# Layer 1's time steps from 32 stationary weight columns in four column groups

## What was changed

The time steps are computed in two pieces. Behind the projection of block 0, eight products with the 32 columns of `dtw` stationary and 256 tokens moving go to four column groups of one bank, two chunks of 128 channels to each group. VectorE copies the bank to `s5_tmp`. Behind the projection of block 1, for each half of the tokens one product of `s5_tmp` with `pick` (four identities of 32 x 32 on top of each other) sums the four parts and turns them to tokens by heads. `pick` gets 32 columns instead of 8 and is made before the time steps; the router, which already worked in this way, uses its first 8 columns. Some semaphores are merged: the router's four into one, and the counter for the tails of `inv_cnt` on GpSimd into `consts`, for which GpSimd waits once ahead of its loop.

```diff
@@ -156,7 +156,7 @@
         dtw = sb("dtw", [P, KC, HEADS])
         rw = sb("rw", [P, KC, NE])
         rwg = cT[:, :, 0:NE]
-        pick = sb("pick", [P, NE])
+        pick = sb("pick", [P, HEADS])
         bro = sb("bro", [P, 3 * HEADS + NE])
         hd = sb("hd", [P, 6, NB, HEADS])
         rt = sb("rt", [P, 6, NB, NE])
...
@@ -564,10 +564,11 @@
             c.inc(g.iota(slot_iota[:, :], [[1, P]], base=0, channel_multiplier=0,
                          allow_small_or_imprecise_dtypes=True), "consts")
             for i, win in enumerate(POOL_WINDOWS):
-                c.inc(g.memset(inv_cnt[:, i, 16:TOK], 1.0 / win), "inv_tail")
+                c.inc(g.memset(inv_cnt[:, i, 16:TOK], 1.0 / win), "consts")
             c.inc(g.memset(ct, 0.0), "s5_zero")
             c.inc(g.memset(bx, 0.0), "s5_zero")
 
+            pool.wait_ge(s["consts"], c.n["consts"])
             for i, win in enumerate(POOL_WINDOWS):
                 b = band[:, i]
                 c.then(g.memset(b, 1.0), "consts")
...
@@ -1157,6 +1157,10 @@
             mods(2 * NADA - 2, 2 * NADA)
 
             dve.wait_ge(s["l1_in"], 96)
+            dve.wait_ge(s["consts"], 2)
+            c.inc(v.tensor_reduce(pick[:, :], ident.rearrange("p (j r) -> p r j", j=4), AX.X, ALU.add), "dt_taken")
+            dve.wait_ge(s["dt_part"], 1)
+            c.inc(v.tensor_copy(s5_tmp[:, :], ps[3][:, 0:TOK]), "dt_taken")
             dve.wait_ge(s["dt_mm"], 1)
             dt_bias = bro[:, 0:HEADS].unsqueeze(1).broadcast_to([P, NB, HEADS])
             c.then(tt(hd[:, DA], bank(6, NB, HEADS), dt_bias, ALU.add), step)
...
@@ -1187,8 +1191,6 @@
 
 
             scale_cols(4, MODS1, mod[:, 1, 4], norm_col(1, 2))
-            dve.wait_ge(s["consts"], 2)
-            c.inc(v.tensor_reduce(pick[:, :], ident.rearrange("p (j r) -> p r j", j=4)[:, 0:NE, :], AX.X, ALU.add), "rwg_ready")
             c.inc(tt(rwg, rw[:, :, :], gs[:, :].unsqueeze(2).broadcast_to([P, KC, NE]), ALU.mult), "rwg_ready")
             r_bias = bro[:, 3 * HEADS:3 * HEADS + NE]
...
@@ -1755,10 +1757,16 @@
                 ins.then_inc(s["xbc_mm"], 1)
                 if n == 0:
                     pe.wait_ge(s["l1_in"], 96)
+                    for kc in range(KC):
+                        j = kc % 4
+                        ins = mm(ps[3][32 * j:32 * j + 32, 0:TOK], dtw[:, kc, :], hT[:, kc], start=kc < 4, stop=kc >= 4)
+                    ins.then_inc(s["dt_part"], 1)
+                if n == 1:
                     pe.wait_ge(s["ada_copied"], NADA + 2)
+                    pe.wait_ge(s["dt_taken"], 2)
                     for b in range(NB):
-                        ins = chain(ps[6][:, HEADS * b:HEADS * b + HEADS],
-                                    [(hT[:, kc, P * b:P * b + P], dtw[:, kc, :]) for kc in range(KC)])
+                        ins = mm(ps[6][:, HEADS * b:HEADS * b + HEADS], s5_tmp[:, P * b:P * b + P], pick[:, :],
+                                 start=True, stop=True)
                     ins.then_inc(s["dt_mm"], 1)
                 if n % 4 == 3:
                     pe.wait_ge(s["xbc_mm"], n + 1)
```

More of the change, by code:

```diff
@@ L305, in hybrid_trunk @@
             ada_copied ada_turned ada_summed mod_ready inv_ready band_ready
-            step_exp step_ready mag_ready inv_tail turn_ready turn_sin tab_ready tab_sin s5_zero bx_ready b_turned bt_ready c_turned ct_ready
+            step_exp step_ready mag_ready turn_ready turn_sin tab_ready tab_sin s5_zero bx_ready b_turned bt_ready c_turned ct_ready
             xn_ready turned hT_low hT_high gs_ready u_mm u_ready pool_mm pool_in_ready pool_out_mm pool_out
@@ L309, in hybrid_trunk @@
             sq_done rg_ready root_in root_done xroot_done out_mm x_ready dve_step             f_mm f_silu f_act
-            dt_mm dt_pre act_step dt_ln a_exp da_ready cs_mm cs_exp ncs_ready
+            dt_part dt_taken dt_mm dt_pre act_step dt_ln a_exp da_ready cs_mm cs_exp ncs_ready
             xbc_mm conv_done silu_done xs_turned xs_ready b_turned1 btok_ready z_mm z_silu
             cs_saved dec_min dec_exp cb_mm cbm_ready m_ready xw_ready xdt_ready y1_mm st_mm st_ready y_ready
-            y_turned yT1_a yT1_b rwg_ready bias_mm bias_taken part_mm part_taken logit_mm rt_pre rt_exp
-            mask_ready pos_mm cnt_ready turns_ready acc_zero slots_zero slots_ready hot_ready gather_mm hg_low hg_ready gT_mm gT_ready
+            y_turned yT1_a yT1_b rwg_ready route_mm route_taken rt_pre rt_exp
+            mask_ready cnt_ready turns_ready acc_zero slots_zero slots_ready hot_ready gather_mm hg_low hg_ready gT_mm gT_ready
             e_silu e_act e_turned actT_ready y_low y_high scat_mm acc_done
@@ L578, in _ @@
                 pool.wait_ge(s["inv_ready"], 1)
-                pool.wait_ge(s["inv_tail"], 4)
                 c.then(g.tensor_tensor(b, b, inv_cnt[:, i:i + 1].broadcast_to([P, NB, TOK]), ALU.mult), "band_ready")
@@ L614, in _ @@
             g.memset(y_sb, 0.0)
-            pool.wait_ge(s["part_mm"], 1)
+            pool.wait_ge(s["route_mm"], 2)
             g.memset(acc, 0.0).then_inc(s["acc_zero"], 1)
@@ L1020, in residual @@
                 if n == 3:
-                    dve.wait_ge(s["bias_mm"], 1)
-                    c.inc(tt(r_bias, r_bias, ps[5][:, 0:NE], ALU.add), "bias_taken")
+                    dve.wait_ge(s["route_mm"], 1)
+                    c.inc(tt(r_bias, r_bias, ps[5][:, 0:NE], ALU.add), "route_taken")
                 dve.wait_ge(s["x_ready"], 2 * n)
@@ L1264, in _ @@
             c.then(v.reciprocal(rst[:, 0:2], stat[:, 2:4]), step)
-            dve.wait_ge(s["part_mm"], 1)
-            c.inc(v.tensor_copy(s5_tmp[:, :], ps[4][:, 0:TOK]), "part_taken")
-            dve.wait_ge(s["logit_mm"], 1)
+            dve.wait_ge(s["route_mm"], 2)
+            c.inc(v.tensor_copy(s5_tmp[:, :], ps[4][:, 0:TOK]), "route_taken")
+            dve.wait_ge(s["route_mm"], 3)
             for b in range(NB):
@@ L1288, in _ @@
             c.then(tt(rt[:, GATE], rt[:, GATE], rst[:, 8:10].unsqueeze(2).broadcast_to([P, NB, NE]), ALU.mult), step)
-            dve.wait_ge(s["pos_mm"], 1)
+            dve.wait_ge(s["route_mm"], 4)
             c.then(stt(rt[:, POS], bank(1, NB, NE), 999.0, rt[:, SEL], ALU.add, ALU.mult), step)
@@ L1870, in _ @@
             pe.wait_ge(s["yT1_b"], 8)
-            pe.wait_ge(s["rwg_ready"], 2)
+            pe.wait_ge(s["rwg_ready"], 1)
             for b in range(NB):
@@ L1878, in _ @@
                     chain(ps[5][:, 0:NE], [(mod[:, 1, 3, kc:kc + 1].broadcast_to([P, P]), rw[:, kc, :]) for kc in range(KC)])\
-                        .then_inc(s["bias_mm"], 1)
+                        .then_inc(s["route_mm"], 1)
                     stay_warm(WARM_ROUTE, 4)
@@ L1882, in _ @@
             stay_warm(WARM_ROUTE, 6)
-            pe.wait_ge(s["bias_taken"], 1)
+            pe.wait_ge(s["route_taken"], 1)
             for i, kc in enumerate((0, 4, 1, 5, 2, 6, 3, 7)):
@@ L1887, in _ @@
                 ins = mm(ps[4][32 * j:32 * j + 32, 0:TOK], cT[:, kc, :], hT2[:, kc], start=i < 4, stop=i >= 4)
-            ins.then_inc(s["part_mm"], 1)
+            ins.then_inc(s["route_mm"], 1)
             stay_warm(WARM_PART, 3)
-            pe.wait_ge(s["part_taken"], 1)
+            pe.wait_ge(s["route_taken"], 2)
             for b in range(NB):
-                ins = mm(ps[5][:, NE * b:NE * b + NE], s5_tmp[:, P * b:P * b + P], pick[:, :], start=True, stop=True)
-            ins.then_inc(s["logit_mm"], 1)
+                ins = mm(ps[5][:, NE * b:NE * b + NE], s5_tmp[:, P * b:P * b + P], pick[:, 0:NE], start=True, stop=True)
+            ins.then_inc(s["route_mm"], 1)
             stay_warm(WARM_LOGIT, 3)
@@ L1898, in _ @@
             chain(ps[1][:, NE:2 * NE], [(tri[:, :], sel[:, 1]), (ones[:, :], sel[:, 0])])
-            chain(ps[1][:, 2 * NE:3 * NE], [(ones[:, :], sel[:, 0]), (ones[:, :], sel[:, 1])]).then_inc(s["pos_mm"], 1)
+            chain(ps[1][:, 2 * NE:3 * NE], [(ones[:, :], sel[:, 0]), (ones[:, :], sel[:, 1])]).then_inc(s["route_mm"], 1)
             def gather(n, k, between=lambda: None):
```

## The computation

```python
proj = h @ w_in                       # (256, 1024) @ (1024, 6176)
z, xbc, dt_raw = split(proj)          # 2048, 4096 and 32 columns
xbc = silu(causal_conv4(xbc) + conv_b)
dt = softplus(dt_raw + dt_bias)       # (256, 32): the time steps
a = -exp(a_log)
cs = cumsum(dt * a) in chunks of 64
y = ssd_scan(xs, dt, a, bm, cm) + d_skip * xs
```

## Baseline

| | before |
|---|---|
| time, median of 3 runs | 1552.39 us (1552.3 to 1553.26) |
| time of the profiled execution | 1550.02 us |
| its span | 1548.3 us |
| TensorE matmuls busy | 1498.4 us, 97% of the span |
| TensorE weight loads busy | 855.2 us, 55% |
| VectorE busy | 412.4 us, 27% |
| ScalarE busy | 212.1 us, 14% |
| GpSimd busy | 82.9 us, 5% |
| mean granted TensorE clock | 0.997 |
| share of TensorE in the chain that ended last | 89% |

### Its profile

How to read it: one execution, slowest core, us unless ns; L and a number is a source line. 1 busy time by engine, 2 the same in 40 slices (tenths; PEclk the granted TensorE clock), 3 DMA queues, 4 the chain that set the end, 5 groups by cost and what they waited for, 6 DMA issues and landing times.

```text
span 1548.3 us, 23307 instructions
## 1 busy us (share of the span) xinstructions
PE 1498.4 (97%) x10049; PEld 855.2 (55%) x10050; DVE 412.4 (27%) x902; ACT 212.1 (14%) x412; POOL 82.9 (5%) x105
## 2 busy tenths in 40 slices
PE   8999999999999999999998899999999999999997
PEld 6644787777588855554342333443456734567533
DVE  6792442221255556232020110010110010200202
ACT  3331200000321154220000000000000010000001
POOL 5260000000000012000000000000000000000000
PEclk9999999999999999999999999999999999999999
DMA  9777676765645425658999999989999999999995
GB/s 334 254 261 285 223 266 224 270 217 190 231 178 217 135 97 204 252 230 335 406 411 407 410 412 409 409 307 409 409 411 406 409 413 407 411 411 405 410 397 222
DMA packets 160935, 491.36 MB, mean 317 GB/s; under 512 B 16368, under 2 KB 19376, under 8 KB 148528
## 3 DMA queue, kind: packets, MB, share of 16 engines
q1 hardware_dynamic: 153024, 482.52, 80.6%
q10 hardware_dynamic: 7792, 7.14, 1.6%
HBM read 488.54 MB, written 1.09 MB: 316 GB/s over the span
## 4 chain that ended last, share of the span: by engine, by line
PE 89%; DMA 6%; DVE 2%; issue 1%; SPq 1%; ACT 0%; POOL 0%; DVEq 0%
PE bank L1962 28%; PE bank L1451 23%; PE bank L2001 14%; PE bank L1684 5%; PE bank L1793 4%; DMA arena<-in_moe_w_down 3%; PE bank L1858 3%; PE bank L1925 2%; PE bank L1954 2%; DMA ring<-in_mix_w_in 1%; PE bank L1982 1%; PE bank L1476 1%; SPq L474 1%; PE bank L1808 1%; DMA ring<-in_ada_w 1%
## 5 line engine op out<-in xcount | busy, mean ns | idle before, releaser
L1962 PE MATMUL bank<-ring,arena 128*32 128x256 f32 (+2 forms) x3336 | 390.6, 449 | 9.9 <-issue 6.6
L1962 PEld LDWEIGHTS bank<-ring,arena 128*32 128x32 f32 (+1 forms) x3336 | 168.0, 122 | 215.1 <-issue 155.5
L1451 PE MATMUL bank<-arena,ring 128*128 128x256 f32 x1264 | 279.4, 380 | 1.3 <-ACT arena L759 1.0
L1451 PEld LDWEIGHTS bank<-arena,ring 128*128 128x128 f32 x1264 | 237.4, 190 | 33.5 <-ACT arena L759 1.5
L1376 DVE TENSOR_TENSOR arena<-arena,bank 128x512 f32<-128x512 f32 (+2 forms) x42 | 24.3, 597 | 560.1 <-PE bank L1962 511.1
L2001 PE MATMUL bank<-arena 128*32 128x256 f32 (+1 forms) x1368 | 161.5, 459 | 3.0 <-DMA arena<-in_moe_w_down 3.0
L2001 PEld LDWEIGHTS bank<-arena 128*32 128x32 f32 (+1 forms) x1368 | 63.1, 120 | 92.8 <-issue 67.7
L910 ACT ACTIVATE arena<-bank 128x512 f32<-128x512 f32 (+2 forms) x42 | 21.0, 525 | 609.2 <-PE bank L1982 521.6
L2001 PE MATMUL bank<-ring,arena 128*32 128x256 f32 (+1 forms) x760 | 90.7, 458 | 2.2 <-DMA ring<-in_moe_w_down 2.2
L1962 PE MATMUL bank<-arena 128*32 128x256 f32 (+1 forms) x760 | 91.9, 458 | 0.0
L1684 PE MATMUL bank<-ring,arena 128*128 128x512 f32 x176 | 76.7, 594 | 1.5 <-PE bank L1451 1.5
(11 more groups left out here) (307 smaller groups left out, 1136.1 us busy)
## 6 DMA issues: line engine op xcount, KB each, us to landing
ring<-in_moe_w_gate SPq DMA_DIRECT2D x96, 1024.0 KB, 19.8
ring<-in_moe_w_up SPq DMA_DIRECT2D x88, 1024.0 KB, 18.4
arena<-in_moe_w_down SPq DMA_DIRECT2D x72, 1024.0 KB, 18.4
ring<-in_ada_w SPq DMA_DIRECT2D x24, 2048.0 KB, 9.5
ring<-in_moe_w_down SPq DMA_DIRECT2D x40, 1024.0 KB, 14.8
ring<-in_m_w_in SPq DMA_DIRECT2D x12, 2048.0 KB, 8.4
arena<-in_moe_w_up SPq DMA_DIRECT2D x24, 1024.0 KB, 18.6
arena<-in_moe_w_gate SPq DMA_DIRECT2D x16, 1024.0 KB, 18.6
```

The lines of the kernel that those rows point to most:

```text
L1451: ins = mm(out_, l, r, start=i == 0, stop=i == len(pairs) - 1, **kw)
L1962: ins = mm(ps[base + b // per][m * h:m * h + m, w * (b % per):w * (b % per) + w], hcur3[:, kc, m * b:m * b + m], sl[:, kc - half * rows, w ...
```

## On the chip

About level: a run takes 0.39% more time than it did.

| | before | after |
|---|---|---|
| time, median of 5 runs | 1552.39 us (1551.99 to 1554.1) | 1561.23 us (1559.73 to 1561.9) |
| time of the profiled execution | 1550.02 us | 1561.9 us |
| its span | 1548.3 us | 1560.2 us |
| mean granted TensorE clock | 0.997 | 0.991 |
| code-load transfers (queue q8) | 88 | 89 |

The ratio after to before is 1.0039, 95% interval 1.0027 to 1.0052: slower by 6 us by the ratio and by 9 us between the medians, where 0.5 us was forecast. The two profiled executions are 11.9 us apart. One run of a kernel further down, of nine, took 2750.55 us at a mean clock of 0.652; it is a slow run and counts in no ratio.

The account below looks back on a forecast made before the run. TensorE was taken as the bound around the change, by projection chains of 3.46 us; 1.7 us saved became a 2.3 us wait, so 1552.4 + 0.5 = 1552.9 us, range 1550.8 to 1554.4.

Parts of the forecast that it names:

- TensorE saves 1.7 us of work in the mixer: Mixer time steps: two short pieces of about 1.3 and 0.5 us of issue replace about 3.5 us, saving 1.7 us.
- VectorE begins 1.7 us later, and the saving becomes a wait of 2.3 us for the first SiLU: Mixer, behind block 1's projection: VectorE starts at about 425.7 instead of 424.00; TensorE waits 2.3 us for block 0's SiLU.
- The turn comes 0.5 us later than before: Mixer, block 0's transposition on TensorE: at about 431.2 instead of 430.72, 0.5 us later.
- From then on TensorE is slower per block than VectorE, so the shift stays constant: Behind block 0's turn: the 0.5 us delay carries unchanged to the end, 1552.4 + 0.5 = 1552.9 us.
- The other edits move no work of any weight: Edits besides the time steps' two pieces: no work of any weight moved, no time added to the forecast.
- The rival, by which the wait drops the clock and the next chain runs at half rate: Mixer, behind the 2.3 us gap: 3.46 us chain at half rate, 1556.4 us; chance of slower by over 0.2%: 0.08.
- The argument against the rival: Earlier profile: a stretch with 1.64 us idle in 6 showed a granted clock of 1.00, so no clock drop expected.

## Review

### Why the prediction missed

**The main cause is where the experts' code lies, which the prediction left out.** The change makes TensorE's program 24 instructions shorter ahead of the experts (six float32 products of four instructions each). At the jump into expert 2 TensorE then stops twice, 2.84 and 4.87 us, where it stopped once, 2.85 us. Between the two stops it runs one matmul instruction, and in the second it waits for no semaphore, weights or engine that the profile shows. A transfer of the code-load queue begins inside each stop (at 880 to 881 us and at 885 to 886), and the stop ends behind it, at 882.68 and 888.16; the clock stands at 0.51 behind the second. 6.8 us are lost there in the profiled pair, of 11.9. Another new stop, of 1.12 us, stands at a later entry, ahead of 1465.09 us, and one of 2.10 us has grown to 2.67. The cause was shown both ways: with 24 instructions added to a branch that never runs, the kernel with the change took 1551.78 us (ratio to the one before 0.9989, interval 0.9975 to 1.0003) and both new stops were gone; with 24 left out of that branch, the kernel without the change took 1561.2 us (1.0048, 1.0031 to 1.0065) and had the stop of 4.87 us and one of 1.20 us at the later entry. With the code position held, the time steps' new form costs or gains nothing that can be measured.

Point by point:

- *TensorE saves 1.7 us of work in the mixer.* Right in kind, 2.1 us in size: the 16 short instructions hold it 1.0 us (421.50 to 422.50), where 1.3 was forecast, and the four others 0.36 us (426.06 to 426.42), where 0.5 was, against 3.5 us before.
- *VectorE begins 1.7 us later, and the saving becomes a wait of 2.3 us for the first SiLU.* The wait was 2.05 to 2.06 us. (By the prediction's own terms, second piece to 425.6 and a projection of 3.46 us, TensorE arrives at 429.1 and not 428.9, and the wait comes to 2.1 us.) With the code position put back VectorE began at 425.26 us instead of 424.00, 1.3 us later, or 1.4 us counted from the start of the time steps.
- *The turn comes 0.5 us later than before.* 0.2 us, measured from the start of the time steps, in the kernel with the code position put back; 0.3 us from block 0's projection in the kernel after.
- *"From then on TensorE is slower per block than VectorE, so the shift stays constant": 1552.9 us.* This is the step that failed: it puts everything behind the mixer at no change. It follows data and engines, and they add no loss: with the code position put back the first product of expert 2 starts at 878.09 us, against 878.35 before. But code is loaded too, and that cost 7.5 us by the ratio when the code alone was moved. TensorE runs in eight expert bodies reached by jumps, and 24 instructions fewer ahead of them move every one of those bodies against the borders of the loaded pieces. 1561.23 us lies outside the range of 1550.8 to 1554.4.
- *"The other edits move no work of any weight."* Right: with all edits but the time steps' products the kernel took 1551.58 us (0.9994, 0.998 to 1.0008).
- *The rival, by which the wait drops the clock and the next chain runs at half rate, 3.5 us.* In the profiled execution of the kernel after, the chain took 5.31 us instead of 3.62, 1.7 us more: half the price named. With the same wait of 2.05 us and the code put back it took 3.62. So the wait of 2 us does not always bring the fall. The argument against the rival, a stretch of the head with 1.64 us idle in 6 at a clock of 1.00, was weak: the same stretch stood at 0.72 after, with 1.84 us idle. Filling the wait with products of no use delayed the turn by 0.46 us, as the filler took 2.7 us. That kernel took 1554.21 us against 1551.78, but it also moved the code ahead of expert 0, where the stop grew from 1.32 to 2.58 us, so the 2.4 us are not the filler's price alone.

The Trainium skill, page "Runtime: NRT & Kernel Launch", section "Instruction fetch mechanics", says that the code is refilled in blocks of 16 KiB, 256 instructions, and that a taken branch to a target that isn't held has to wait until its block has been fetched. On the size the trace agrees: 88 transfers carry 1.44 MB, 16.4 KB each. On the wait too: TensorE stops at this jump for 2.71 to 2.85 us in all six kernels, and the stop ends behind a transfer. That the target now lies just ahead of a block's end is inferred, from the single matmul instruction between the stops and from the second transfer, which begins about 3 us behind the first product in both kernels but is waited for only in the one after. Shown is that 24 instructions more or fewer ahead of the experts take the second stop of 4.87 us away or bring it.

Left over in the profiled pair are 1.17 us in the head, where the clock stood at 0.72 instead of 1.00, and about 1.1 us between the mixer and expert 2, where it stood at 0.57 in the router. The head's fall also came in the kernel whose only edit was the never-run branch, so it isn't the change's; whether the router's is stays open. In the mixer 0.3 us go to the new order and 1.7 us to the slow chain. Two later entries of experts add 0.57 and 1.18 us, by the times at which their first products start (1255.49 us against 1243.76, and 1465.09 against 1452.18); these belong to the code's position too, as the kernel without the change and with its code moved stops there for 2.80 and 1.20 us. These terms come to 12.9 us; 1.0 us of it comes back in the last expert, where the kernel before waits 0.23 and 0.55 us for its last weights and the one after doesn't wait.

### What to carry to other kernels

Where a kernel jumps between bodies of code, every instruction added or removed ahead of them moves their entries against the blocks in which code is loaded; here 24 TensorE instructions cost 7.5 us by the ratio, where the whole edit takes 2.1 us of work off TensorE. Before a small edit is judged, count the instructions by which it changes the program, look for new idle time with no releaser behind the jumps and for the code-load transfers around it, and test the edit with the old positions, padded in a branch that never runs. Work that is taken off a busy engine can be lost again if its result then comes later: here VectorE, which uses it, began 1.3 us later, and the saving became a wait.

### What the runs showed of the hardware that was not expected

- A second stop at a jump's target is longer than the first: 4.87 us against 2.8 us, the same length in two kernels, while the DMA engines were fully busy (share 1.03 in this stretch). In both the next piece of code was fetched only about 3 us behind the first product at the target (882.68, and 885 to 886 us; 880.64, and 883 to 884 us).
- The clock falls at different places from kernel to kernel with the same waits: behind a wait of 2.06 us the next chain took 5.31 us in one, behind one of 2.05 us it took 3.62 us in another.
- Behind the stop of 4.87 us the clock stood at 0.51 for 884 to 891 us in one kernel and at 0.53 for 881 to 892 us in the other; the mean clock of the runs with the stop was 0.991 to 0.994, of those with the code position alone put back 0.995 to 0.997. Neither is a sign of the stop by itself: 30 runs of the kernel before span 0.991 to 0.998, and one kernel with a single stop of 2.71 us stood at 0.72 from 880 to 886 us.
